# A transformer layer on eight cores: 192 local keys with stacked nearer rows, and other homes for weight tiles

### Which function is being tuned?

```python
h = rms_norm(x, norm1_g)
aq, ak, av, bq, bk, bv, cq, ck, cv, ciq, cik, ciw = split(h @ w_in)      # w_in 2048 x 4424
oa = diff_attention(...)             # 4 heads, all 512 keys, causal by chunks of 64
# group B: 8 query heads, 2 key heads
kb, vb = band(bk), band(bv)          # own chunk and the chunk before it: 128 keys
s = qc @ kb * scale + bias           # masked where the chunk does not exist
p = softmax([s, sink])[..., :-1]
ob = p @ vb
oc = dsa_attention(...)              # 4 heads, 128 keys chosen by an indexer
x = x + concat(oa, ob, oc) @ w_out
g, u = split(rms_norm(x, norm2_g) @ w_up)                                # 2 x 5632 columns
g = causal_dwconv(g, conv_w, conv_b) # width 3
return x + (gelu(g) * u) @ w_down
```

### Which lines change?

The local attention (group B) keeps 192 keys: the nearer half of key quarter 2 (64 rows) and all of quarter 3. GpSimd copies those 64 rows, high and low parts side by side, into `near_rows`; for them a bkv weight tile takes four matmuls (two of them with high and low rows stacked into 128) and six for quarter 3, where it took six and six. The two halves of the stacked sum are added by one ScalarE copy and one DVE add. Places: half 1 of quarter 2 is free for two single tiles from tile 32 on (it was part of wide places from tile 41), half 1 of quarter 3 gives two singles from tile 41; tiles 24 and 25 land at the start of the keys' memory, from tile 12 on; two new single places, at `natq_at` and `rows_at + TILE`, are free from tile 74 on. The residual is kept as two halves of 1024 columns on 64 partitions each. Several small loads share semaphores: the lambda step waits for all five of them. The convolution's parameters are loaded later, and positions of some attention steps are moved by fractions of a tile.

```diff
-B_KEYS = 256
+B_KEYS = 3 * CHUNK
+B_TILES = ((2, CHUNK), (3, P))
+SQUARES_END = 12
...
+    put(18, ("near",))
...
-    wide_places += [(KEYS_END + 1, a, TILES) for a in both_halves(2, 3, 1)]
...
-                     (MIX_END, keys_at + 5 * TILE, TILES), (SOFT_END, SPARE, TILES), (UP_AT, hi_at, TILES)]
+                     (MIX_END, keys_at + 5 * TILE, TILES), (MIX_END, natq_at, TILES), (MIX_END, rows_at + TILE, TILES), (SOFT_END, SPARE, TILES), (UP_AT, hi_at, TILES)]
+    single_places += [(half_ends[1], a, TILES) for a in both_halves(2, 3, 1)] + [(KEYS_END + 1, a, TILES) for a in both_halves(3, 4, 1)]
...
     for i in range(WIDE_FROM):
+        if i == len(late_slot + ring_slots) + SQUARES_END - 1:
+            free[i:i] = [(keys_at + n * TILE, SQUARES_END) for n in range(2)]
         address, done = free[i]
         take(i, address, done, address)
-        if address not in late_slot or len(free) <= XQ_BEGIN:
+        if (address not in late_slot or len(free) <= XQ_BEGIN) and address not in (keys_at, keys_at + TILE):
...
-    resid = tensor("resid", [D], F32, rows_at)
+    resid = tensor("resid", [D // 2], F32, rows_at)
...
+            elif kind == "near":
+                t, rows = B_TILES[0]
+                pool.wait_ge(x_ready, KT)
+                pool.wait_ge(sq_summed, KT // COL_GROUPS)
+                for n, acts in enumerate((acts_hi, acts_lo)):
+                    for half in range(2):
+                        ins = nc.gpsimd.tensor_copy(near_rows[:, HALF_K * half:HALF_K * (half + 1), n, :], acts[:, half, t, :, P - rows:])
+                ins.then_inc(rows_copied, 1)
...
+                if name == "bkv":
+                    (low, rows), (high, _) = B_TILES
...
+                    copy(near, bank[low][rows:, :], half_copied)
+                    act.wait_ge(pair_done, last)
+                    copy(nat[:, high, 0:256], bank[high][:, 0:256], None, rstd1[:, high:high + 1])
+                    act.wait_ge(half_folded, 1)
...
-                dve.wait_ge(lam_loaded, 32)
+                dve.wait_ge(small_loaded, 80)
...
+            elif kind == "evac" and step[1] == BLOCK["bkv"]:
+                low, rows = B_TILES[0]
+                dve.wait_ge(half_copied, 1)
+                v.tensor_tensor(squares[0:rows, :], bank[low][0:rows, :], squares[0:rows, :], ALU.add).then_inc(half_folded, 1)
...
+        def local_keys(i, part, first, last):
...
+                near = [near_rows[:, 2 * j + k] for k in range(2)]
+                nc.tensor.matmul(bank[low][:], near[0].rearrange("p a r -> p (a r)"), hi[:, 0, :], start=first, stop=False)
+                for k in range(2):
+                    nc.tensor.matmul(bank[low][0:n, :], near[k][:, 0, :], lo[:, k, :], start=False, stop=False)
+                ins = nc.tensor.matmul(bank[low][:], near[1].rearrange("p a r -> p (a r)"), hi[:, 1, :], start=False, stop=last)
...
+                ins = three(bank[high][:], quarter(acts_hi, high, 2 * j + k), quarter(acts_lo, high, 2 * j + k), hi[:, k, :], lo[:, k, :],
+                            first and k == 0, last and k == 1)
```

More of the change, by code:

```diff
@@ L47 @@
 HEADS = D // HD
-COLUMNS = 229
+COLUMNS = 230
 SUPER = D_FF // BLK
@@ L111 @@
 TURNED_BLOCKS = {"cq": 0, "bq0": 2, "bq1": 7}
+FOLDED = ["bkv", *TURNED_BLOCKS]
 EDGE_BANKS = {"cq": 3, "bq0": 1, "bq1": 3}
@@ L149 @@
     ("kroot", BLOCK["ak"]): 35.25, ("kroot", BLOCK["bkv"]): 41.25,
-    ("kturn", BLOCK["ak"], 0): 39, ("kturn", BLOCK["ak"], 1): 39.25, ("kturn", BLOCK["ak"], 2): 39.5, ("kturn", BLOCK["ak"], 3): 39.75,
-    ("kturn", BLOCK["bkv"], 0): 53.25, ("kturn", BLOCK["bkv"], 1): 53.75,
+    ("kturn", BLOCK["ak"], 0): 39, ("kturn", BLOCK["ak"], 1): 39.25, ("kturn", BLOCK["ak"], 3): 39.75, ("kturn", BLOCK["bkv"], 0): 53.25,
+    ("kturn", BLOCK["bkv"], 1): 53.75,
     ("evac", BLOCK["cq"]): 48.75, ("evac", BLOCK["bq0"]): 55.25, ("evac", BLOCK["bq1"]): 63.75,
@@ L161 @@
     ("bias_mask", 2, 1): 51.5, ("bias_mask", 3, 0): 53.25, ("bias_mask", 3, 1): 55, ("bias_mask", 4, 0): 62.75,
[L162 to L166, removed]
+    ("scores", 0): 43.5, ("scores", 1): 43.75, ("scores", 2): 48, ("scores", 3): 48.75, ("scores", 4): 55.5, ("scores", 5): 55.5,
+    ("scores", 6): 57.5, ("scores", 7): 59.5, ("scores", 8): 64.75, ("scores", 10): 65.25, ("scores", 11): 66, ("scores", 13): 67.5,
+    ("scores", 14): 68, ("scores", 15): 68.5,
+    ("soft", 0): 44.25, ("soft", 1): 47.5, ("soft", 2): 49.25, ("soft", 3): 52, ("soft", 4): 57, ("soft", 5): 58.25, ("soft", 6): 60.25,
+    ("soft", 7): 61.75, ("soft", 8): 66, ("soft", 9): 66, ("soft", 10): 66.25, ("soft", 11): 67,
     ("turn", 0): 47.5, ("turn", 1): 49.25, ("turn", 2): 53.5, ("turn", 3): 54.25, ("turn", 4): 59.75, ("turn", 5): 61, ("turn", 6): 61,
-    ("turn", 7): 63, ("turn", 8): 66.5,
+    ("turn", 7): 63, ("turn", 8): 66.5, ("turn", 9): 67,
     ("mix", 2): 68.75, ("mix", 3): 72.75,
@@ L272, in program_steps @@
     put(UP_AT + 1, ("ohalo",))
+    put(UP_AT + 1, ("conv_par",))
     put(UP_AT + 4, ("root2",))
@@ L401, in trunk_kernel @@
     fold = tensor("fold", [P], F32, place(P * 4))
+    minus_half = tensor("minus_half", [32], F32, place(128))
+    par = tensor("par", [N_PARAMS], F32, place(N_PARAMS * 4))
+    natq_at = place(TILE)
+    kmask_ac = tensor("kmask_ac", [SEQ], F32, natq_at + BLK * 4)
+    conv_par = tensor("conv_par", [FT, 4], F32, keys_at + 24576)
     reverse = tensor("reverse", [ROWS], F32, natq_at)
     share = tensor("share", [P // COL_GROUPS], F32, natq_at + 288)
[L404 to L408, removed]
     columns, taken = tensor("columns", [COLUMNS], F32, place(COLUMNS * 4)), 0
@@ L493, in trunk_kernel, with resid_cols, col_block @@
     squares = tensor("squares", [BLK], F32, pT_at)
-    resid = tensor("resid", [D], F32, rows_at)
+    resid = tensor("resid", [D // 2], F32, rows_at)
+    assert HEADS * ROWS * 4 >= TILE
+    def resid_cols(cols):
+        half, first = divmod(cols.start, D // 2)
+        return resid[OWN * half:OWN * (half + 1), first:first + cols.stop - cols.start]
+    def col_block(c):
+        return resid_cols(slice(c * BLK, (c + 1) * BLK))
     kT_a = tensor("kT_a", [4, SEQ], F32, keys_at)
@@ L689, in over, with key_rows @@
         return ap.rearrange("p (n a) -> p n a", a=1).to_broadcast([ap.shape[0], n, size])
+    def key_rows(b, t):
+        return dict(B_TILES)[t] if b == BLOCK["bkv"] else P
     def norm_source(step):
@@ L696, in norm_source @@
             return natq[0:ROWS, 0:g * w], (g, w), q_ss[0:ROWS, 0:g]
-        return nat[:, step[2], 0:g * w], (g, w), k_ss[:, step[2] * g:(step[2] + 1) * g]
+        rows = slice(0, key_rows(b, step[2]))
+        return nat[rows, step[2], 0:g * w], (g, w), k_ss[rows, step[2] * g:(step[2] + 1) * g]
     def every_head(rows, heads, size):
@@ L766, in _ @@
             if i == TILE_NO["iq", 0]:
[L767 to L771, removed]
+                sp.dma_start(lam_rows[:], lam_in).then_inc(small_loaded, 16)
+                sp.dma_start(sinks[:], sinks_in).then_inc(small_loaded, 16)
+        sp.dma_start(kmask_ac[0:ROWS, :], mask_ac).then_inc(small_loaded, 16)
+        sp.dma_start(flag[0:ROWS, :], row_flag).then_inc(small_loaded, 16)
+        sp.dma_start(far_bias[:], far_in).then_inc(small_loaded, 16)
         for i in range(TILE_NO["iq", PAIRS - 1] + 1, WIDE_FROM):
@@ L860, in _ @@
                 else:
-                    pool.wait_ge(pair_done, SPARE_END if step[1] == 5 else B_HALF_END)
+                    pool.wait_ge(pair_done, SPARE_END if step[1] == 5 else half_ends[0])
                 src = bass.AP(tensor=bias_dram.tensor, offset=f0 * BIAS_SPAN + near, ap=[[1, ROWS], [BIAS_SPAN, heads], [1, SEQ - near]])
-                pool.dma_start(dst[:, :, near - s0:], src).then_inc(bias_loaded[step[1]], 16)
+                pool.dma_start(dst[:, :, near - s0:], src).then_inc(bias_loaded[step[1]][0], 16)
             elif kind == "hide":
                 pool.wait_ge(selected, 1)
-                pool.wait_ge(masks_loaded, 48)
+                pool.wait_ge(small_loaded, 80)
                 linked(nc.gpsimd.tensor_tensor(selection[0:ROWS, :], selection[0:ROWS, :], kmask_ac[0:ROWS, :], ALU.add))
@@ L893, in _ @@
                 pool.wait_ge(pair_done, MIX_END)
-                pool.dma_start(resid[0:OWN, :], xq[0:OWN, :]).then_inc(resid_loaded, 16)
+                for half in (slice(0, D // 2), slice(D // 2, D)):
+                    pool.dma_start(resid_cols(half), xq[0:OWN, half]).then_inc(resid_loaded, 16)
                 pool.wait_ge(q_turned, len(q_norms))
                 for c in range(COLS):
-                    pool.dma_start(x_halo[HALO * c:HALO * (c + 1), :], xq[OWN:, c * BLK:(c + 1) * BLK]).then_inc(halo_loaded, 16)
-                pool.dma_start(conv_par[:], conv_in).then_inc(conv_loaded, 16)
+                    pool.dma_start(x_halo[HALO * c:HALO * (c + 1), :], xq[OWN:, c * BLK:(c + 1) * BLK]).then_inc(edge_loaded, 16)
+            elif kind == "conv_par":
+                pool.wait_ge(pair_done, UP_AT)
```

(87 more changed lines are left out.)

64 lines of the change are left out of this document (32 added, 32 removed).

### What did one profiled run look like?

The page is one execution under the profiler, slowest core; times in us unless marked ns, Lnnn a source line. Parts: engine busy times, 40 slices in busy tenths (PEclk is TensorE's granted clock), DMA queues, the critical chain, the costliest instruction groups (busy, mean ns, idle before and its releaser), DMA issues.

```text
span 660.2 us, 7125 instructions; the slowest of 8 cores (652.0 to 660.2 us)
## 1 busy us (share of the span) xinstructions
PE 621.7 (94%) x2794; PEld 284.9 (43%) x2794; DVE 190.5 (29%) x414; ACT 167.3 (25%) x339; POOL 55.5 (8%) x85
## 2 busy tenths in 40 slices
PE   4999999999999999999999999999999999977675
PEld 3877678782238982223333333333333333211111
DVE  3764879844668310040110111011001101000000
ACT  5876742524356530010210111011101100000000
POOL 2000001163533020000000000000000000000000
PEclk9998999999999999999999999999999999989799
DMA  7999946589999999999999999999999999999993
GB/s 214 292 303 325 331 137 244 164 274 285 314 313 308 360 295 329 338 322 341 325 330 329 329 327 335 338 338 338 319 339 335 331 336 341 336 332 333 339 335 129
DMA packets 40907, 202.69 MB, mean 307 GB/s; under 512 B 4848, under 2 KB 11776, under 8 KB 22122
## 3 DMA queue, kind: packets, MB, share of 16 engines
q1 hardware_dynamic: 40170, 200.66, 91.5%
q0 software_dynamic: 704, 1.58, 1.1%
HBM read 201.65 MB, written 0.57 MB: 306 GB/s over the span
## 4 chain that ended last, share of the span: by engine, by line
PE 79%; DMA 14%; DVE 3%; ACT 2%; issue 1%; SPq 0%; DVEq 0%; ACTq 0%
PE bank L1594 23%; PE bank L1459 15%; DMA w_two<-in_w_down 13%; PE bank L1466 8%; PE bank L1444 7%; PE bank L1446 6%; PE bank L1445 6%; PE bank L1475 4%; PE bank L1500 2%; PE bank L1755 2%; PE bank L1617 2%; PE bank L1707 2%; DMA w_raw<-in_w_ckv 1%; DVE w_lo L1172 1%; ACT w_hi L918 1%
## 5 line engine op out<-in xcount | busy, mean ns | idle before, releaser
L1594 PE MATMUL bank<-w_two,x2T 128*66 128x512 f32 x320 | 140.0, 594 | 0.0
L1459 PE MATMUL bank<-w_two,gated 128*64 128x512 f32 x296 | 72.6, 624 | 19.5 <-DMA w_two<-in_w_down 19.5
L1594 PEld LDWEIGHTS bank<-w_two,x2T 128*66 128x66 f32 x320 | 43.3, 138 | 94.7 <-issue 94.6
L1404 DVE SCALAR_TENSOR_TENSOR conv<-bank,conv_par,conv 128x64 f32<-128x64 f32 x88 | 18.9, 277 | 217.2 <-ACT conv L1119 216.8
L1444 PE MATMUL bank<-w_hi,acts_hi 128*128 128x512 f32 (+2 forms) x192 | 73.6, 383 | 1.3 <-DVE w_lo L1172 1.2
L1446 PE MATMUL bank<-w_hi,acts_lo 128*128 128x512 f32 (+2 forms) x192 | 72.1, 375 | 0.0
L1445 PE MATMUL bank<-w_lo,acts_hi 128*128 128x512 f32 (+2 forms) x192 | 72.0, 375 | 0.0
L1459 PE MATMUL bank<-w_two,x2T 128*64 128x512 f32 x288 | 68.1, 602 | 0.0
L1459 PEld LDWEIGHTS bank<-w_two,gated 128*64 128x64 f32 x296 | 19.9, 141 | 70.7 <-DMA w_two<-in_w_down 36.8
L1172 DVE TENSOR_TENSOR w_lo<-w_raw,w_hi 128x1024 fp32r<-128x1024 f32 (+1 forms) x40 | 45.4, 1145 | 12.4 <-ACT w_hi L918 12.3
L918 ACT ACTIVATE w_hi<-w_raw 128x1024 fp32r<-128x1024 f32 (+1 forms) x40 | 38.5, 991 | 29.4 <-PE bank L1446 28.0
(11 more groups left out here) (228 smaller groups left out, 633.5 us busy)
## 6 DMA issues: line engine op xcount, KB each, us to landing
w_two<-in_w_up SPq DMA_DIRECT2D x76, 1024.0 KB, 26.2
w_two<-in_w_down SPq DMA_DIRECT2D x37, 1024.0 KB, 31.2
w_raw<-in_w_in SPq DMA_DIRECT2D x32, 512.0 KB, 17.6
w_two<-in_w_out SPq DMA_DIRECT2D x15, 1024.0 KB, 22.1
w_raw<-in_w_up SPq DMA_DIRECT2D x24, 512.0 KB, 25.6
w_two<-in_w_q SPq DMA_DIRECT2D x11, 1024.0 KB, 7.7
w_two<-in_x_and_v SPq DMA_DIRECT2D x7, 1024.0 KB, 12.7
w_raw<-in_w_down SPq DMA_DIRECT2D x13, 512.0 KB, 31.0
```

The lines of the kernel that those rows point to most:

```text
L1404: ins = v.scalar_tensor_tensor(conv[:, j, :], window, cp[:, tap:tap + 1], conv[:, j, :], ALU.mult, ALU.add)
L1459: ins = nc.tensor.matmul(bank[b][OWN * k:OWN * (k + 1), :], lhs(k), tile_of(i)[:, k, :], start=first, stop=last)
L1594: ins = nc.tensor.matmul(bank[b][0:ROWS, :], x2T[:, 2 * j + part, :], tile_of(i)[:, part, :], start=j == 0 and part == 0, stop=j == PAIRS ...
```

### What were the times without the change?

| | |
|---|---|
| median of 3 runs | 662.04 us (660.91 to 662.45) |
| the profiled execution's own time | 662.01 us |
| its span, slowest core (core 3) | 660.2 us; the eight cores 652.0 to 660.2 |
| busy: PE, PEld, DVE, ACT, POOL | 621.7, 284.9, 190.5, 167.3, 55.5 us |
| read from HBM | 201.65 MB, 306 GB/s over the span |
| chain that ended last | PE 79%, DMA 14%, DVE 3%, ACT 2%, issue 1% |
| mean granted TensorE clock, slowest core | 0.990 |

### What did the forecast say?

The weight stream was taken to set the end, with places freed by PE limiting it around block bkv. Gains of 3.7 us (PE) and 1.3 us (second hole) summed to 5.0 us, giving 657.0 us, range 653.5 to 660.8.

### What happened to the run time?

About level: a run takes 0.41% more time than it did.

| | before | changed kernel |
|---|---|---|
| median of 5 runs | 662.04 us | 665.69 us |
| ratio of the changed kernel to the one before | | 1.0041, 95% interval 1.0021 to 1.0060 |
| profiled execution: own time, span of the slowest core | 662.01, 660.2 us | 664.01, 662.2 us |
| mean span of the eight cores, profiled execution | 656.0 us | 658.5 us |
| busy of the slowest core: PE, DVE, ACT, POOL | 621.7, 190.5, 167.3, 55.5 us | 620.5, 191.2, 168.3, 59.8 us |

The median of the changed kernel takes in one run of 714.14 us, in which four cores had a granted clock of 0.85 to 0.89; the ratio is over the other runs (664.01 to 666.06 us).

What follows compares the result with a forecast made beforehand.

Steps and rivals of the forecast that it cites:

- The weight stream sets the end: From 160 us on the DMA engines are full; in the last 100 us PE idles 7.5 and 19.5 us for tiles.
- PE is 3.7 us earlier at tile 40, and every later place with it: Block bkv: ten matmuls a tile instead of twelve, eight tiles save 3.7 us; places at or behind tile 40 come sooner.
- The two places at tile 32 instead of 41 are a loan: 1 MB comes forward, worth up to 3.1 us, but places up to tile 41 stay the same in number; counted as nothing.
- The smaller local scores and the two places at tile 74 shrink the hole at 220 to 240 us, 1.3 us: At 220 to 240 us a DMA share of 0.91 loses 1.8 us; 1.3 us of it was counted as gain.
- The copies, the add and the halves cost nothing that shows: GpSimd copies, the add and the residual's halves lie beside a busy PE; no cost was counted.
- The rival named, a stall of the lambda step on the masks: Masks land late, splits behind stall PE; with the longer bkv evacuation some 7 us, 664 us; chance of slower 0.12.

### Why was the prediction wrong?

**The main cause.** The new places for weight tiles cost more than the rest of the change gains. The added places are single ones, and the room of key quarters 2 and 3 was turned from two wide places into four single ones. From tile 40 on, 82 weight tiles then come as loads of 512 KB instead of 44, in a stream that keeps the DMA engines full to the end. With all other parts of the change kept and only the old places put back, the kernel took 0.9978 of the time before (0.9966 to 0.9989); with the changed places 1.0024 (1.0001 to 1.0047) beside the kernel before on a second such chip, 3.0 us for 38 single loads more, 0.08 us each. On that second chip the kernel with the old places and 1 MB less room took 0.9975 (0.9960 to 0.9990), 654.5 against 658.5 us. (The chips are other ones than that of the result, where the changed kernel took 1.0041.) The cut by itself was tried in the kernel before: with nothing but its two wide places split into four single ones, free at the same time, it took 1.0026 (1.0013 to 1.0038), 1.7 us more for 28 single loads more. At that price 38 make 2.3 us (an estimate); what the remaining 1 us or so comes from, earlier places or more room, isn't shown.

**The weight stream sets the end: right.** From 240 to 600 us the DMA share stays between 0.97 and 1.04 on every core in both traces (windows of 10 to 100 us), and PE waits for w_down tiles in the tail. The forecast drew the wrong limit from it: if the stream sets the end, the way in which it is cut is a cost of its own, and the forecast had no term for that. In these two traces most of the cost sits in the last arrival: at tiles 248 to 263 the last of a load's sixteen arrivals came 6.0 us behind the middle one before the change and 9.2 us after it, and PE waits for the last. That the cut makes this gap isn't shown: with only the cut changed it was 6.1 us, against 5.2 us in the changed kernel with the old places on the same chip, and there the middle arrival was 1.4 us later as well.

**PE is 3.7 us earlier at tile 40, and every later place with it: the first half right, the second wrong.** With ten matmuls a tile instead of twelve PE was 3.7 us ahead at tile 40. Part of that was a step that transposes keys (four matmuls of 128 x 128, 0.5 us), moved from ahead of tile 40 to behind it and paid there. Behind tile 40 the first two steps of the scores, now next to each other, also hold PE for 3.0 us (core 3, from 150.8 us) where they took 1.0 us each. At tile 64 the lead was 1.9 us, at tile 71 1.0 us. Between them the changed kernel's PE stands still where the shortened local softmax comes late: on core 3, 195 to 216 us, it idles 1.2 us ahead of the transpose of `soft_b` where it idled 0.2 us, and the granted clock, 1.00 before in 200 to 210 us, is 0.86. PE's lines ahead of that transpose in this window, line, operation, busy, mean ns and idle before, in the changed kernel:

```profile
L1801 PE MATMUL bank<-ident,soft_b 66*128 66x66 f32 x5 | 1.1, 226 | 0.0
L1801 PE MATMUL bank<-ident,soft_b 66*64 66x66 f32 x5 | 1.1, 221 | 1.2 <-DVE soft_b L1367 1.2
```

That idle time ends at 206.85 us, and from 207.1 to 210.5 us the granted clock is 0.50, the lower of its two levels (1.2 GHz). Four of the eight cores have such a stretch (0.83 to 0.86 in 200 to 210 us), none before. The window: us, busy PE, PEld, DVE, ACT, POOL, PEclk, DMA share, GB/s:

```profile
207.10:210.50 3.40, 3.40 (x16) 3.16 (x15) 2.66 (x12) 1.14 (x6) 0.00 (x0) 0.50 1.03 347
```

What the stream feels is the lead where it runs out of places, at 210 to 240 us: 1.0 us, not 3.7. The kernel with the old places shows what the rest of the change, the PE part with it, is worth at the end: 1.4 us (0.7 to 2.2). Two steps failed, then: this term, 3.7 us against about 1.4, and the term that is missing, the price of the single places.

**The two places at tile 32 instead of 41 are a loan: right, and the loan was called in full.** 1.4 MB more had arrived at 160 us, none at 260 us. But "I count nothing for it" priced the cut at nothing: with the two new places left out and the quarters in four single places, the kernel took 1.0025 (1.0009 to 1.0041), by the ratios 3.1 us above the one with wide quarters and the same room (0.9978).

**The smaller local scores and the two places at tile 74 shrink the hole at 220 to 240 us, 1.3 us: wrong.** On core 3 the idle DMA time from 210 to 240 us grew from 1.9 to 4.4 us, because the stream ran into it from further ahead. The two places by themselves brought nothing. Added alone to the kernel with the old places, they moved it from 0.9978 to 1.0004, and the idle DMA time there, as a mean of the cores, from 4.3 to 6.0 us; added to the kernel with the quarters already in single places, they left the time where it was (1.0025 and 1.0024), and the idle time went from 7.1 to 6.7 us. Room is not what lacks: 1 MB less of it from tile 86 on gave 0.9975.

**The copies, the add and the halves cost nothing that shows: right but for half a microsecond.** With all of them in, the kernel is faster than before. But PE takes 7.0 us for tiles 20 to 23, in which GpSimd copies the 64 nearer rows, where it took 6.6 us (mean of the cores), and it does so in all six traces that have the copies and not in the two without. VectorE's splits of weight tiles take longer beside the copies. Two of them on core 3, before and then changed, and one pair of the copies:

```profile
68.31 2.36 DVE L1172 TENSOR_TENSOR w_lo<-w_raw,w_hi 128x1024 fp32r<-128x1024 f32 x2 [0.66 <-ACT w_hi L918]
68.25 2.77 DVE L1220 TENSOR_TENSOR w_lo<-w_raw,w_hi 128x1024 fp32r<-128x1024 f32 x2 [0.66 <-ACT w_hi L952]
69.10 2.39 POOL L939 CAST near_rows<-acts_hi 128x512 fp32r<-128x512 f32 x2
```

That is most of the 0.7 us by which PE was late at tile 24; no run left the copies alone out. The rival named, a stall of the lambda step on the masks, is in neither trace; no wait of DVE on a DMA is among its forty longest. Slower came by another road.

**What stays open.** A single load differs from half a wide one in two ways, packets of 4 KB instead of 8 KB and one load more; no run held one fixed. The cost doesn't add up evenly either: 10 single loads more made 1.7 us, 30 made 3.1 us and 38 made 3.0 us, each with an uncertainty of 1 us and more, and the last two across two chips. And the quarters' single places came together with two of them free sooner; only in the kernel before was the cut changed by itself.

### What carries over to other kernels?

Where the transfers are full to the end, look at how a change cuts them before counting what it frees: a place that is big enough for one unit where the others take two can have a price in every load that uses it, and earlier room only lends. A lead of the engine that frees the places counts at the next point where the stream runs out of them, so follow it from there, not from where it was won. Extra places are worth joining in pairs where they can be, or leaving out; the two new ones were not tried as a pair here.

### What did the runs show of the hardware?

The sixteen arrivals of one load drift apart while the stream is full. Right after the hole at 240 us they lie 3.4 us apart in the kernel before (mean of tiles 120 to 135 and of the cores) and 4.7 us in the changed one; at tiles 248 to 263 it is 9.8 and 14.1 us, at tiles 344 to 359 14.3 and 15.3 us. PE waits for the last of the sixteen. The middle arrival hardly moves between these two: at tiles 344 to 359 it came at 608.9 us in both, the last one at 616.8 and 618.6. Where the changed kernel and the one with the old places and less room ran on one chip, the middle one was at 603.1 and 603.0 us (the same tiles), the last one at 612.7 and 609.0. So a mean rate of 334 GB/s, the same within 0.3% in both traces from 300 to 560 us, hides how late the last part comes. That lateness is not all of the loss: the 0.4 MB by which the changed kernel is behind at 560 us are 1.2 us at that rate. "Nothing at all orders DMAs across the 16 engines", says the Trainium skill, "DMA: Bandwidth & Descriptors", section "Two DMAs through the same engine are not ordered"; the spread in these traces agrees.

A load of 1 MB and two of 512 KB are not the same on this chip when sixteen engines are full: 0.06 us a single load in the kernel before with nothing but the cut changed, 0.08 us between the changed kernel with the old and with the new places. The Trainium skill, "DMA: Bandwidth & Descriptors", section "Bandwidth", advises loads of at least 1 MiB for 75% of the peak and more, from loads that GpSimd issued; here SyncE issues them, and these runs agree in the direction, with a small cost: 1.7 us of 657 for 28 such loads.

Work on GpSimd isn't free for VectorE beside it: two splits of weight tiles took 2.77 us while GpSimd copied, in all six traces with the copies, against 2.36 us in the two without.
